# Down products by quarters of the output, spreading in four row groups, a first gather in turned form

### What does this kernel compute?

```python
x  = x + concat(RMSNorm(oA), RMSNorm(oB)) @ W_out
hf = rms_norm(x, ffn_norm)                       # 256 x 1024
logits = hf @ w_router + b_router                # top 4 of 32, softmax of the 4
# for each expert e, with its tokens:
g = minimum(xb @ w_gate[e] + b_gate[e], 7)
u = clip(xb @ w_up[e] + b_up[e], -7, 7)
act = (u + 1.0) * (g * sigmoid(1.702 * g))
y = (act @ w_down[e] + b_down[e]) * gate_weight
x = x + segment_sum(y)                           # back to the tokens
out = rms_norm(x, final_norm)
```

### What was edited?

- A down product writes 256 columns in place of 512. The four column groups hold the four quarters of the output instead of two halves of the output times two parts of the inner dimension. The rows that are evicted after it are 256 wide.
- The spreading uses four row groups of 32 rows, one for each quarter, with 256 columns each. Each sum bank now holds one quarter of the output for both halves of the tokens. The end is signalled once.
- The chain from the turned gate and up rows to the activated values is done in two halves; the down products of the first half wait for the first only.
- The gates are turned in the bank of the gate and up rows.
- The first gather yields its tokens already turned: 16 products with xs as weights, 32 columns each, instead of 8 products, a copy and two transposes.
- The bias turns come around the router's product, the bias copy comes ahead of the residual copy, and the residual is waited for in the first pass. The final scaling waits for both sums of squares.

```diff
-        yrows = temp(1792, 512)
+        act_half = [act_t.rearrange("p (m h s) -> p h m s", h=2, s=SLOTS)[:, h] for h in range(2)]
+        yrows = temp(1792, 256)
...
-        sums = [ctx.enter_context(nc.psum_tensor(f"sums{c}", [P, 2 * 512], F32)) for c in range(TC)]
-        banks += [sums[c][:, n * 512:(n + 1) * 512] for c in range(TC) for n in range(2)]
+        four = ctx.enter_context(nc.psum_tensor("sums", [P, 4 * 512], F32))
+        banks += [four[:, n * 512:(n + 1) * 512] for n in range(4)]
+        sums = [four[:, :].rearrange("p (q c n) -> p c q n", q=4, c=TC)[:, c] for c in range(TC)]
...
             last.then_inc(exp_ready, 1)
-            for c in range(TC):
-                act.activation(sums[c][:, :], acc[:, c, :], ACT.Copy).then_inc(residual_done, 1)
             act.wait_ge(biases_done, 1)
             act.wait_ge(sq_done, 8)
-            act.dma_start(bd, b_down[0].rearrange("e (j n) -> e j n", j=2)).then_inc(bd_in, 16)
             for j in range(2):
                 last = act.activation(bias_e.rearrange("p e (m j h) -> p j h m e", j=2, h=2)[:, j],
                                       banks[3][:, j * FC * E:(j + 1) * FC * E].rearrange("p (h m e) -> p h m e", h=2, e=E),
                                       ACT.Copy)
             last.then_inc(bias_ready, 1)
+            for c in range(TC):
+                act.activation(sums[c], in_quarters(acc[:, c, :]), ACT.Copy).then_inc(residual_done, 1)
+            act.dma_start(bd, b_down[0].rearrange("e (j n) -> e j n", j=2)).then_inc(bd_in, 16)
+
             def rows_out(n):
                 act.wait_ge(gathered, n)
                 act.activation(in_twos_out(xrow), in_twos(banks[X_BANK][:, 0:256]), ACT.Copy).then_inc(xrow_ready, 1)
             act.activation(blank[:, :], nv0[:, :], ACT.Sigmoid)
-            rows_out(1)
...
-                act.wait_ge(gate_clamped, p + 1)
-                act.activation(sg, g_part, ACT.Sigmoid, scale=ALPHA).then_inc(sig_ready, 1)
+                for h in range(2):
+                    act.wait_ge(gate_clamped, 2 * p + 1 + h)
+                    act.activation(sg_half[h], g_half[h], ACT.Sigmoid, scale=ALPHA).then_inc(sig_ready, 1)
                 act.wait_ge(G_turned, p + 1)
-                act.activation(GT, banks[Y_BANK][:, 0:SEQ], ACT.Copy).then_inc(GT_ready, 1)
+                act.activation(GT, banks[ROWS_BANK][:, 0:SEQ], ACT.Copy).then_inc(GT_ready, 1)
                 act.wait_ge(unit_used[UNITS - 1], p + 1)
-                act.activation(yrows, banks[Y_BANK][:, :], ACT.Copy).then_inc(yrows_ready, 1)
+                act.activation(yrows, banks[Y_BANK][:, 0:256], ACT.Copy).then_inc(yrows_ready, 1)
             for c in range(TC):
-                act.wait_ge(sums_done, c + 1)
+                act.wait_ge(sums_done, 1)
                 if c:
                     act.wait_ge(sq_done, 8 + c)
-                sum_squares(sums[c][:, :], junk, 8 + c)
+                sum_squares(sums[c], in_quarters(junk), 8 + c)
...
+            def turn_biases(tiles):
+
+                for n in tiles:
+                    j, m = divmod(n, FC)
+                    if m == 0:
+                        pe.wait_ge((bg_in, bu_in)[j], 16)
+                    last = pe.transpose(banks[3][:, n * E:(n + 1) * E], rows_of((bg, bu)[j], m), ident[0:E, 0:E])
+                return last
+
+            turn_biases(range(4))
             pe.wait_ge(cst_in, 16)
             pe.wait_ge(lgT_ready, 1)
             for c in range(TC):
                 last = pe.matmul(banks[1][:, c * E:(c + 1) * E], lgT[:, c * P:(c + 1) * P], fold, start=True, stop=True)
             last.then_inc(logits_done, 1)
-
-            def turn_biases(j, b, landed):
-
-                pe.wait_ge(landed, 16)
-                for m in range(FC):
-                    at = (j * FC + m) * E
-                    last = pe.transpose(banks[3][:, at:at + E], rows_of(b, m), ident[0:E, 0:E])
-                return last
-
-            turn_biases(0, bg, bg_in)
+            turn_biases(range(4, 2 * FC)).then_inc(biases_done, 1)
             pe.wait_ge(r_step, R_SEL)
             pe.matmul(banks[1][:, 0:E], tri, sel[:, 0, :], start=True, stop=True)
             pe.matmul(banks[1][:, E:2 * E], tri, sel[:, 1, :], start=True, stop=False)
             pe.matmul(banks[1][:, E:2 * E], ones, sel[:, 0, :], start=False, stop=True).then_inc(ranks_done, 1)
             pe.matmul(banks[2][0:E, 2:3], sel[:, 0, :], ones[:, 0:1], start=True, stop=False)
             pe.matmul(banks[2][0:E, 2:3], sel[:, 1, :], ones[:, 0:1], start=False, stop=True).then_inc(counts_done, 1)
-            turn_biases(1, bu, bu_in).then_inc(biases_done, 1)
             pe.wait_ge(xs_done, TC)
...
-            gather(1)
+            def gather_turned():
+
+                pe.wait_ge(S_ready, 1)
+                for kk in range(2):
+                    for k in range(4):
+                        at = 2 * P + kk * P + k * SLOTS
+                        for c in range(TC):
+                            last = pe.matmul(banks[X_BANK][:, at:at + SLOTS],
+                                             xs[:, c, k * 2 * P:(k + 1) * 2 * P].rearrange("t (p k) -> t k p", k=2)[:, kk, :],
+                                             S[:, c, :], start=(c == 0), stop=(c == TC - 1))
+                last.then_inc(gathered, 1)
+
+            gather_turned()
...
-            def downs(e):
+            def downs(p, e):
                 for j in range(4):
                     u = 8 + j
                     pe.wait_ge(unit_in[u], 16 * e + 16)
-                    for half in range(2):
-                        for kk in range(2):
-                            k = 2 * j + kk
-                            q = 2 * half + kk
-                            at = kk * F + half * 512
-                            last = pe.matmul(banks[Y_BANK][q * SLOTS:(q + 1) * SLOTS, :],
+                    if j == 0:
+                        pe.wait_ge(act_ready, 2 * p + 1)
+                    if j == 2:
+                        pe.wait_ge(act_ready, 2 * p + 2)
+                    for kk in range(2):
+                        k = 2 * j + kk
+                        for q in range(4):
+                            at = kk * F + q * 256
+                            last = pe.matmul(banks[Y_BANK][q * SLOTS:(q + 1) * SLOTS, 0:256],
                                              act_t[:, act_at(k):act_at(k) + SLOTS],
-                                             unit(e, u)[:, at:at + 512], start=(j == 0), stop=(j == 3))
+                                             unit(e, u)[:, at:at + 256], start=(k == 0), stop=(k == KC - 1))
                     last.then_inc(unit_used[u], 1)
...
                 pe.wait_ge(G_ready, p + 1)
                 for c in range(TC):
-                    last = pe.transpose(banks[Y_BANK][:, c * P:(c + 1) * P], G[:, c, :], ident)
+                    last = pe.transpose(banks[ROWS_BANK][:, c * P:(c + 1) * P], G[:, c, :], ident)
                 last.then_inc(G_turned, 1)
             def spread(n, last=False):
                 pe.wait_ge(GT_ready, n + 1)
                 pe.wait_ge(yrows_ready, n + 1)
                 for c in range(TC):
-                    for half in range(2):
-                        rows = slice(half * 2 * SLOTS, (half + 1) * 2 * SLOTS)
-                        out_of = pe.matmul(banks[SUM_BANK[2 * c + half]], GT[rows, c * P:(c + 1) * P], yrows[rows, :],
-                                           start=False, stop=last, skip_group_check=True)
-                    if last:
-                        out_of.then_inc(sums_done, 1)
-
-            def down_biases():
+                    for q in range(4):
+                        rows = slice(q * SLOTS, (q + 1) * SLOTS)
+                        out_of = pe.matmul(banks[SUM_BANK[q]][:, c * 256:(c + 1) * 256], GT[rows, c * P:(c + 1) * P],
+                                           yrows[rows, :], start=False, stop=last, skip_group_check=True)
+                if last:
+                    out_of.then_inc(sums_done, 1)
+
+            def down_biases(passes):
                 pe.wait_ge(bd_in, 16)
+                pe.wait_ge(yrows_ready, passes + 1)
                 for c in range(TC):
-                    for n in range(2):
-                        last = pe.matmul(banks[SUM_BANK[2 * c + n]], rT[:, 1, c * P:(c + 1) * P], bd[:, n, :],
+                    for q in range(4):
+                        last = pe.matmul(banks[SUM_BANK[q]][:, c * 256:(c + 1) * 256], rT[:, 1, c * P:(c + 1) * P],
+                                         bd[:, q // 2, q % 2 * 256:(q % 2 + 1) * 256],
                                          start=False, stop=False, skip_group_check=True)
                 last.then_inc(bdown_done, 1)
+                pe.wait_ge(bdown_done, 1)
             def one_pass(p, e):
                 pe.wait_ge(xT_ready, p + 1)
+                pe.wait_ge(GT_ready, p + 1)
                 gates_and_ups(e, e == 0)
                 gather(p + 2)
                 turn_gu(p)
```

(62 more changed lines are left out.)

### Where does the old version spend its time?

The page is one execution under the profiler, slowest core; times in us unless marked ns, Lnnn a source line. Parts: engine busy times, 40 slices in busy tenths (PEclk is TensorE's granted clock), DMA queues, the critical chain, the costliest instruction groups (busy, mean ns, idle before and its releaser), DMA issues.

```text
span 1075.8 us, 17043 instructions
## 1 busy us (share of the span) xinstructions
PE 903.3 (84%) x6751; PEld 353.7 (33%) x6751; DVE 229.6 (21%) x670; ACT 164.7 (15%) x370; POOL 15.1 (1%) x38
## 2 busy tenths in 40 slices
PE   7999989999997996656689999999788566666996
PEld 4555443333332331112133333333232122111332
DVE  3245532221221220011112221222111111011221
ACT  1224331111110110000011111111011000000111
POOL 1200000000000000000000000000000000000000
PEclk9999989999999997889799999999899888778999
DMA  9973269999999999999999999999999999999995
GB/s 322 408 327 157 89 237 423 421 407 421 421 421 422 421 421 421 421 421 420 422 422 420 422 422 420 422 419 422 421 422 420 422 422 420 422 420 422 421 420 240
DMA packets 64382, 421.18 MB, mean 392 GB/s; under 512 B 8012, under 2 KB 9192, under 8 KB 15176
## 3 DMA queue, kind: packets, MB, share of 16 engines
q1 hardware_dynamic: 62656, 419.80, 94.5%
q10 hardware_dynamic: 1672, 0.62, 0.3%
HBM read 419.35 MB, written 1.05 MB: 391 GB/s over the span
## 4 chain that ended last, share of the span: by engine, by line
PE 38%; DMA 28%; SPq 25%; DVE 5%; issue 2%; ACT 2%; DVEq 0%; POOL 0%; ACTq 0%
SPq L391 25%; PE bank L922 15%; DMA ring<-w_up 12%; PE bank L938 8%; DMA ring<-w_gate 8%; DMA ring<-w_down 5%; PE bank L699 4%; DMA wout_a<-w_up 3%; PE sums L699 2%; PE bank L868 2%; DVE wout_a L1277 1%; PE bank L772 1%; PE sums L772 1%; PE bank L951 1%; DVE wout_a L1286 1%
## 5 line engine op out<-in xcount | busy, mean ns | idle before, releaser
L922 PE MATMUL bank<-ring,wout_a 128*32 128x512 f32 x2808 | 395.2, 661 | 120.8 <-DMA ring<-w_up 110.8
L922 PEld LDWEIGHTS bank<-ring,wout_a 128*32 128x32 f32 x2808 | 113.8, 117 | 367.4 <-issue 366.6
L938 PE MATMUL bank<-ring,wout_a 128*32 128x512 f32 x1408 | 165.0, 595 | 20.0 <-DVE wout_a L1289 13.0
L1277 DVE TENSOR_TENSOR wout_a<-bank,qT_a 128x512 f32<-128x512 f32 x48 | 33.2, 692 | 694.4 <-PE bank L951 694.4
L636 ACT ACTIVATE wout_a<-bank 128x512 f32<-128x512 f32 x48 | 28.7, 597 | 496.4 <-PE bank L922 496.4
L968 PE MATMUL sums<-wout_a 64*128 64x512 f32 x392 | 97.4, 615 | 0.8 <-ACT wout_a L643 0.8
L938 PEld LDWEIGHTS bank<-ring,wout_a 128*32 128x32 f32 x1408 | 47.5, 109 | 106.3 <-issue 62.5
L643 ACT ACTIVATE wout_a<-bank 128x512 f32<-128x512 f32 x48 | 28.7, 597 | 192.1 <-PE bank L938 192.1
L868 PE MATMUL bank<-xs,wout_a 128*32 128x256 f32 x784 | 56.3, 401 | 0.0
L968 PEld LDWEIGHTS sums<-wout_a 64*128 64x128 f32 x392 | 33.8, 186 | 32.8 <-issue 32.8
L922 PE MATMUL bank<-wout_a 128*32 128x512 f32 x152 | 40.9, 662 | 4.4 <-DMA ring<-w_up 4.4
(11 more groups left out here) (191 smaller groups left out, 515.7 us busy)
## 6 DMA issues: line engine op xcount, KB each, us to landing
ring<-w_gate SPq DMA_DIRECT2D x118, 1024.0 KB, 26.5
ring<-w_up SPq DMA_DIRECT2D x117, 1024.0 KB, 26.6
ring<-w_down SPq DMA_DIRECT2D x117, 1024.0 KB, 26.4
ring<-w_in SPq DMA_DIRECT2D x9, 1024.0 KB, 14.3
acc<-w_down SPq DMA_DIRECT2D x7, 1024.0 KB, 26.9
wout_a<-w_gate SPq DMA_DIRECT2D x6, 1024.0 KB, 25.1
wout_a<-w_up SPq DMA_DIRECT2D x6, 1024.0 KB, 26.1
acc<-w_up SPq DMA_DIRECT2D x5, 1024.0 KB, 26.3
```

The source lines that it names most:

```text
L922: last = pe.matmul(banks[ROWS_BANK][q * SLOTS:(q + 1) * SLOTS, :], x_k, unit(e, 2 * j + side)[:, at:at + 512], start=(k == 0), stop=(k == ...
L938: last = pe.matmul(banks[Y_BANK][q * SLOTS:(q + 1) * SLOTS, :], act_t[:, act_at(k):act_at(k) + SLOTS], unit(e, u)[:, at:at + 512], start=( ...
L1277: dve.tensor_tensor(gu.rearrange("p (b s) -> p b s", s=SLOTS), banks[TURNED_BANK][:, :].rearrange("p (b s) -> p b s", s=SLOTS), bias_e[:, ...
```

### What were the times without the change?

| | |
|---|---|
| median of 3 runs | 1081.26 us |
| profiled execution, its own time | 1078.32 us |
| span of that execution | 1075.8 us |
| granted TensorE clock, mean | 0.935 |
| TensorE busy | 903.3 us (84%) |
| VectorE busy | 229.6 us (21%) |
| ScalarE busy | 164.7 us (15%) |
| data read from HBM | 419.35 MB |
| gate and up products, L922, 2808 instructions of 128x512 | 395.2 us, 661 ns each |
| down products, L938, 1408 instructions | 165.0 us, 595 ns each |
| spreading, L968, 392 instructions | 97.4 us, 615 ns each |
| eviction of the down rows, L643, 48 times 128x512 | 28.7 us, 597 ns each |

### What happened to the run time?

The kernel needs nearly the same time, 0.29% more.

The changed kernel takes 1083.47 us (median of 20 runs, 1081.40 to 1088.55), and the kernel before took 1081.84 us in the 20 runs beside it (1078.40 to 1084.11). The ratio over all runs is 1.0029, with a 95% interval of 1.0020 to 1.0039: slower by about 3 us (the two medians alone are 1.6 us apart). That is within 0.5%, but clear of the noise, and against the forecast direction.

The account below looks back on a forecast made before the run. The prediction took the weight transfers to bound the expert stage. From 1081.3 us it took off 0.5 us for an earlier start of the first gates and 0.2 us at the end, giving 1080.6 us, range 1077 to 1084 us.

Parts of the forecast that it names:

- The direction: Whole kernel: 1080.6 us against 1081.3, no change within 0.5%; chances 0.09 faster, 0.85 same, 0.06 slower.
- the sum: Whole kernel: 1081.3 - 0.5 - 0.2 = 1080.6 us.
- two terms of it: Before the weights flow again, 0.5 us gained by earlier first gate products; after the last down product, 0.2 us gained.
- the price of an instruction in the turned gather: First gather: 0.22 us for two instructions with 128-wide weights, so 3.5 us for 32, against 1.93 us before.
- The strongest way to a slower end: First gather: strided weights at half clock, 0.2 us an instruction, first gates 3 us later, end 1084 us; slower 0.06.
- What lies inside the passes is worth nothing: Expert stage, 48 passes: savings inside them only let TensorE wait longer for weights; nothing counted.
- The bias turns and the later residual: Ahead of the gather: bias turns leave, part of 0.5 us gained; load into acc waits about 1 us, harmless.
- The end: After the last down product: shorter eviction and spreading, but final product waits for both squares; 0.2 us gained.

Follow-up runs that it names:

- run with fillers: The changed kernel with three filler products of 512 columns on TensorE and the bias turns moved into the wait for the ranks: 1084.25 us, ratio 1.0039.

### Why was the prediction wrong?

**The direction.** The forecast was 1080.6 us, a small gain; the kernel became slower, 1083.47 us, ratio 1.0029. The number lies in the range (1077 to 1084 us) and the change is within 0.5%, but its sign was missed, and with it the cause of the outcome. That the time fell inside the range was no merit of the sum: two terms of it had the wrong sign.

**The main cause: the turned first gather.** The first pass's tokens are gathered with the data as weights, so that they come out already turned. That takes 7.00 us where the gather in rows took 1.93 us. The copy and the two transposes that it saves do not make up for it, so the first gate products start 15.88 us after the router's product instead of 12.49 us, 3.4 us later. They free the first places of the ring of weights. Once the units requested ahead have landed, the transfers stand still until a place is free, and the next one was issued 3.7 us after these products had started, in both kernels. In the 36 us from the router's product on the transfers ran at 310 instead of 357 GB/s, which is 4.0 us of transfers at the later 421 GB/s. With the gather in rows put back alone in the changed kernel the ratio to the kernel before was 0.9992 (0.9978 to 1.0006). With the turned gather as the only change to the kernel before it was 1.0047 (1.0029 to 1.0065).

**The step that failed: the price of an instruction in the turned gather.** The prediction took 0.22 us for two instructions with 128-wide weights, from the products that rank the tokens (the ranks' products), and so 3.5 us for the 32 of the gather. The term was half of what it measured, 7.00 us. The row taken was run at granted clock 1.00 (2.4 GHz), the gather in that place at 0.50 (1.2 GHz), where the older gather's own row already stood (147.77 us, with the clock at 0.50 from about 147.7 us on). At that level the same ranks' products take 0.42 us for two in the changed kernel (147.56 to 147.98 us), and within one run with fillers the gather's instructions took 0.12 us at 1.00 and 0.21 us at 0.50. The prediction had written down that the clock is half right behind this place, and used the price of the full clock for it. With 7.0 us in place of 3.5 us, its own sum, which had the gates 0.5 us sooner (0.4 us by its own figures, 152.0 against 152.4 us), would have given them 3 us later than before.

The Trainium skill, TensorE: Matmul & The Clock Gate, section LDWEIGHTS (loading the stationary operand), gives a weight load's time in ns as its columns divided by 1.2, whatever its rows; the estimate by it for 128 columns is 0.107 us. The traces agree at granted clock 1.00, with 0.11 us an instruction for the ranks' products and 0.12 us for the gather; at 0.50 they show about twice that, 0.21 and 0.22 us.

**Why turning costs at all.** The turned form makes the 1024-wide operand the weights: 32 instructions of 128 weight columns, 4096 in all, where the form in rows loads 16 times 32, 512 in all, with products in four column groups that overlap. Weight loads filled 6.94 of the 7.00 us. What it saved is less: from the end of the gather to the first gate products it is 2.0 us (156.51 to 158.54 us) instead of 4.0 us (149.70 to 153.73 us), without the two transposes and the copy, which stood behind a table load of 1.28 us on ScalarE (149.29 us). The gather was forecast to begin 0.4 us sooner and began 0.3 us later after the router's product (6.85 instead of 6.53 us), since the ranks' products ahead of it ran at half clock already. With the gather 5.07 us longer that is 5.07 + 0.3 - 2.0 = 3.4 us, the whole delay. The Trainium skill, TensorEngine Tiling (Array Packing), section When to Use Tiling, advises to swap the operands and pack in column groups where the moving side has 64 columns or fewer. The rows agree for this gather: with the wide operand moving it took 1.33 to 1.93 us, with 32 moving columns 7.00 us.

**The strongest way to a slower end.** It was named as a stride in the weights together with the half clock, at 0.2 us an instruction, ending at 1084 us. Its price and its time came true, and half of its reason. With contiguous weights, at the same clock, the 32 instructions took 7.01 us, so the stride costs nothing; the clock does. As the half clock stood in the rows read ahead of the change, this way should have been the likeliest case and not a remote one.

**The first pass also ran longer, which was not foreseen.** Its gate and up products took 12.5 us (158.54 to 171.00 us) against 10.3 us before (153.73 to 164.04 us), as the granted clock was at 0.50 until about 167 us, and before it had risen at 158 us. This cost some transfers of its own. With the gather in rows put back in the changed kernel these products took 12.6 us (152.91 to 165.47 us) too; they began 0.9 us sooner after the router's product than in the kernel before, and yet the transfers of the 36 us ran at 359 GB/s against 357, only 0.2 us better, so about 0.7 us went to the longer first pass. In the changed kernel 4.0 us of transfers are missing for a delay of 3.4 us, which leaves 0.6 us for it. With the turned gather as the only change the first pass took 13.9 us (156.79 to 170.65 us), and 4.1 us are missing for a delay of 3.0 us, which leaves 1.1 us. Why the clock rose later in all these kernels was not tested.

**What lies inside the passes is worth nothing.** This step held nearly. A pass became shorter, 14.12 us instead of 14.77 us from gather to gather in a stretch where TensorE never waited for weights, and the changed kernel without the turned gather is as fast as the one before. A DMA share of 1.00 in most of the expert stage is the reason. But from 218 to 222 us the kernel before had a DMA share of 0.83 and lost 1.0 us of transfers, waiting for TensorE to free a place. The changed kernel lost 0.2 us at that place, most likely by its shorter passes. With the turned gather as the only change, a longer first pass and the old passes behind it, this second halt cost 3.7 us. With it the amounts, each from one execution, come near the ratios. For the changed kernel 4.0 - 0.8 + 0.15 us (the end) is 3.4 us, where the ratio gives 3.1 us. For the turned gather alone 4.1 + 3.7 - 1.0 us is 6.8 us, where the ratio gives 5.1 us (3.1 to 7.0 us by the interval).

**The bias turns and the later residual.** The prediction gained time by taking the bias turns out of the way of the gather, and saw no harm in a later load into acc. With the gather in rows put back in the changed kernel the first gate products started 11.61 us after the router's product against 12.49 us. Of these 0.9 us, 0.3 us are an earlier start of the gather (6.22 against 6.53 us), which the moved bias turns allow. The other 0.6 us are the gather itself, 1.33 against 1.93 us, as the clock fell later in that execution. The interval of the ratio is too wide to show either in the time. The later load into acc was issued at 149.83 us in the changed kernel, while the transfers still ran, and no halt came of it.

**The end.** A gain of 0.2 us was forecast; from the last eviction to the first final product it became 0.15 us longer, though the last eviction and the last spreading are 0.2 and 0.8 us shorter. The wait of the first square for both halves, and of the first final product for both squares, cost more than the shorter spreading gave.

### What carries over to other kernels?

Where a stream of transfers sets the time, ask which product restarts it after a gap, and price every instruction ahead of that product; work inside a stretch whose DMA share is 1.00 is worth nothing, but look for short stretches where the share falls while TensorE is busy throughout: there shorter passes can still count (0.8 us here). Take an instruction's price from a row at the same granted clock as the place where the new work will stand, and look at the clock in narrow stretches before taking a row. When a product is turned to save a transposition, count the weight columns it will load: here 4096 instead of 512, to save 2 us between the gather and its first user.

### What was not expected of the hardware?

The granted clock stayed at 0.50 through the turned gather while TensorE was busy for 6.99 of 7.00 us, with instructions of 128 weight columns and 32 product columns. In the run with fillers it went from 1.00 to 0.50 in the middle of that gather, at about 151 us, with no idle time of TensorE from 148.67 us on. The Trainium skill, TensorE: Matmul & The Clock Gate, section What's actually happening, has activity releasing a clock that is otherwise held at half. These two stretches do not show that: the busy column of the profile alone did not tell whether the clock would be full.
